# Residual-stream trunk on one core: first expert pair gathered with the selection as the stationary operand, embedding stores on ScalarE's queue, third weight load split by expert

## The chip, the cores and the metric

The kernel runs on 1 core of one Trainium2 chip. The metric is the device time in microseconds (us) of one execution. The profile is that of one execution; times in it are counted from the start of its span.

## The reference, cut to what matters

The trunk has two layers. Each normalises the residual stream `h` (512 tokens of 1024 values, float32), runs attention, adds a mixture of experts and a gated per-layer embedding:

```python
h = h + mixed @ w_out[i]
h = h + hier_moe(rmsnorm(h, g_moe[i]), w_rg[i], ..., w_gate[i], w_up[i], w_down[i])
gate = jax.nn.sigmoid((rmsnorm(h, g_ple[i]) @ w_pg[i]).astype(jnp.float32))
h = h + (gate * (p[i] @ w_pe[i]).astype(jnp.float32)).astype(h.dtype)
```

`hier_moe` picks one of 4 groups of experts for each token and two of the 8 experts in it. There are 32 experts. Each has a gate, an up and a down matrix of 1024 x 256 values, which are 1 MB each in float32:

```python
for e in range(N_EXPERTS):
    hid = jax.nn.silu(t @ w_gate[e]) * (t @ w_up[e])
    y = y + combine[:, e:e + 1] * (hid @ w_down[e]).astype(jnp.float32)
```

## The kernel before

All tensors live in two large SBUF regions, `low` and `high`, which are cut into pieces whose use changes by stage; `bank` is PSUM, and `ps(b)` is its bank b (128 x 512 float32). Every engine runs its own program, and semaphores order them. The change lies in the stretch from the output projection of a layer to the first expert pair. That stretch comes once a layer: about 326 to 368 us in the first and 978 to 1020 us in the second.

**Experts in pairs.** Experts are taken two at a time, 16 pairs a layer (pairs 0 to 15), with 64 slots for tokens each. `w_pair` is a ring of three buffers of 6 MB, one pair's gate, up and down weights each. Pair 0 goes to buffer 0, pair 1 to buffer 1 and pair 2 to buffer 2. From pair 3 on, SyncE's queue issues the gate and up load of pair n + 3 when TensorE is through with the gate and up product of pair n (`gu_done`, L482 and L483), and the down load when its down product is (`dn_done`, L486). SyncE's queue is served in the order in which it is written, and a wait in it holds everything behind it.

**The start of the queue.** Behind the output projection (`wo_done`) the queue of SyncE issues the three loads of pair 1, then four stores of the per-layer embeddings to DRAM (`emb_rows`, L502; one for each tile of 128 tokens, each waiting for ScalarE's two evictions into `emb_new`), then waits until all four have landed, and only then issues the three loads of pair 2. It has to wait, since `emb_new` (4 tiles of 1024 words) lies in the buffer that pair 2 is loaded to. ScalarE evicts the embeddings from PSUM at L988, eight halves a layer, with two small exponentials for the router between them (L996, L1000).

**The first pair's tokens.** For pairs 1 to 15 the tokens of a pair are gathered from DRAM by GpSimd's queue (L706) and turned by TensorE (L1937). For pair 0 TensorE picks them by a product instead: `pick` is a selection matrix (tokens by slots, 4 tiles of 128 x 128, with the norm factor in it), made by VectorE (L1409, L1411) from the ranks. `first_tokens` (L1941) multiplies it with `h`, and the result comes out turned, with the model dimension on the partitions:

```python
for c in range(DC):          # 8
    for t in range(NT):      # 4
        last = pe.matmul(ps(c // 4, P, off=(c % 4) * P),
                         h[:, t].rearrange("p (q c) -> p q c", c=DC)[:, :, c], pick[:, t], ...)
```

The first operand of `pe.matmul` behind the output is the stationary one, the next the moving one. Here `h` is stationary, and its 128 columns for one c lie 8 words (32 bytes) apart; `pick` moves, 128 columns. VectorE then multiplies with the norm's gain into `xgT` (L1438, called `gained`), twice, and pair 0's gate and up product starts (L1962, 16 `matmul` calls of 512 columns, two experts side by side in the array).

A float32 `matmul` call shows as two instructions of TensorE and two weight loads in the trace; a `transpose` call shows as one.

Of the kernel before, what the change touches and what calls it, by code (L numbers as in the profile page):

```python
# [24 lines left out]
def _program(nc, io, out):  # L25
# [25 lines left out]
    DE = io["w_gate"].shape[3]  # L51
    EC = DE // P
    SLOT = 64
    PAIRS = NE // 2
# [36 lines left out]
    h = cut(0, NT, D)  # L91
    ARENA = NT * D
# [56 lines left out]
    emb_new = cut(ARENA + (PC + 2) * D, NT, D)  # L149
    assert ARENA + (PC + 2) * D <= ARENA + W_UP  # L150
# [106 lines left out]
    def ps(b, n=512, off=0, lo=0, hi=P):  # L257
        return bank[lo:hi, b, off:off + n]
# [61 lines left out]
    emb_stored, emb_in = Signal("emb_stored", 16 * NT), [Signal(f"emb_in{t}", 16, 16, h_in[t]) for t in range(NT)]  # L320
# [3 lines left out]
    pick_ready = Signal("pick_ready", 1)  # L324
    sel_ready, tok_done, tok_ready = Signal("sel_ready", 1), Signal("tok_done", 1), Signal("tok_ready", 1)
# [4 lines left out]
    gu_in = [Signal(f"gu_in{b}", 2 * 16 * (uses[b] - (b == (PAIRS - 1) % RING))) for b in range(RING)]  # L330
    dn_in = [Signal(f"dn_in{b}", 16 * uses[b]) for b in range(RING)]
# [20 lines left out]
    back_in = [Signal(f"back_in{t}", 16) for t in range(NT)]  # L352
# [6 lines left out]
    fin_eps = nc.alloc_semaphore("fin_eps")  # L359
# [55 lines left out]
    def up_tile(u, b, what):  # L415

        first = {"q": (8, 1), "kv": (9, 1), "q_turn": (10, 0), "k_turn": (11, 0)}[what]
        t, odd = divmod(u - first[0], 2)
        return t if b == first[1] and not odd and 0 <= t < NT else None

    with nc.Block() as block:
# [3 lines left out]
        def _(sp):  # L425
# [32 lines left out]
            for L in range(DEPTH):  # L458
# [89 lines left out]
                def load_back(t):  # L548
                    sp.dma_start(back[t], y_rows.rearrange("(a t p) d -> t p a d", a=2, p=P)[t]).then_inc(back_in[t].sem, 16)
# [30 lines left out]
        def _(pool):  # L580
            step = Steps(pool, pool_step)
            made = nc.alloc_semaphore("made")
            pool.memset(ident[:], 0.0).then_inc(made, 1)
            pool.memset(sb_mask[:], 0.0).then_inc(made, 1)
            pool.memset(mla_mask[:], 0.0).then_inc(made, 1)
            pool.memset(before_b[:], 1.0).then_inc(made, 1)
            pool.wait_ge(made, 4)
            pool.affine_select(out=ident[:], in_=ident[:], compare_op=ALU.not_equal, fill=1.0, base=0,
                               pattern=[[-1, P]], channel_multiplier=1).then_inc(made, 1)

            pool.affine_select(out=sb_mask[:], in_=sb_mask[:], compare_op=ALU.is_gt, fill=-BIG, base=0,
                               pattern=[[-1, P]], channel_multiplier=1).then_inc(made, 1)

            pool.memset(mla_mask[0:CHUNK, CHUNK:P], -BIG).then_inc(made, 1)

            pool.affine_select(out=before_b[:], in_=before_b[:], compare_op=ALU.is_gt, fill=0.0, base=0,
                               pattern=[[1, P]], channel_multiplier=-1).then_inc(made, 1)
            pool.wait_ge(made, 8)
            pool.tensor_copy(ident_b[:], ident[:]).then_inc(made, 1)
            pool.memset(ones[:], 1.0).then_inc(made, 1)  # L600
            pool.memset(ones_b[:], 1.0).then_inc(made, 1)
            pool.memset(minus_half[:], -0.5).then_inc(made, 1)
            pool.memset(eps_lat[:, 0:1], EPS / MLA_SCALE ** 2).then_inc(made, 1)
            pool.memset(eps_lat[:, 1:2], EPS).then_inc(made, 1)
            pool.memset(xtra_i[:], 0).then_inc(made, 1)
            pool.memset(xtra_f[:], 0.0).then_inc(made, 1)
            pool.memset(zeros, 0.0).then_inc(made, 1)
            pool.iota(expert_no[:], [[1, NE]], base=0, channel_multiplier=0,
                      allow_small_or_imprecise_dtypes=True).then_inc(made, 1)
            pool.iota(pair_slot[:], [[1, P]], base=0, channel_multiplier=0,  # L610
                      allow_small_or_imprecise_dtypes=True).then_inc(made, 1)
            pool.iota(row_no[:], [[S, 2], [P, NT]], base=1, channel_multiplier=1,
                      allow_small_or_imprecise_dtypes=True).then_inc(made, 1)
            pool.iota(thresh[:], [[SLOT, 7]], base=SLOT, channel_multiplier=0,
                      allow_small_or_imprecise_dtypes=True).then_inc(made, 1)
            pool.iota(xtra_no[:], [[1, 16]], base=0, channel_multiplier=0,
                      allow_small_or_imprecise_dtypes=True).then_inc(made, 1)
            for k in range(ROPE // 2):
                freq = np.float32(10000.0) ** (-np.float32(2 * k) / np.float32(ROPE))
                pool.memset(inv_freq[:, k:k + 1], float(freq)).then_inc(made, 1)  # L620
            pool.wait_ge(made, 22 + ROPE // 2)
# [169 lines left out]
            for t in range(NT):  # L791
                pool.wait_ge(squared.sem, squared.at(DEPTH, t + 1))
                pool.tensor_scalar(ms[:, t:t + 1], ms[:, t:t + 1], EPS, None, ALU.add).then_inc(fin_eps, 1)
                pool.wait_ge(fin_eps, t + 1)
                pool.tensor_tensor(rstd[:, 12 + t:13 + t], ms[:, t:t + 1], minus_half[:, 0:1], ALU.pow).then_inc(fin_root.sem, 1)
# [3 lines left out]
        def _(act):  # L799
# [8 lines left out]
            for L in range(DEPTH):  # L808
# [193 lines left out]


# [102 lines left out]
        def _(dve):  # L1106
# [42 lines left out]
            for L in range(DEPTH):  # L1149
# [261 lines left out]
                dve.tensor_tensor(pick.rearrange("p t (e s) -> p (t e) s", e=2), sel_prod[:, 0], sel_prod[:, 1], ALU.add).then_inc(pick_ready.sem, 1)  # L1411
# [144 lines left out]
                def from_memory(t):  # L1556

                    dve.wait_ge(back_in[t].sem, back_in[t].at(L, 16))
# [83 lines left out]
        def _(pe):  # L1642
            pe.wait_ge(const_ready.sem, 1)

            for L in range(DEPTH):
# [454 lines left out]
```

## Time and profile before

| | |
|---|---|
| time, median of 3 runs | 1336.44 us |
| lowest and highest | 1333.17 and 1339.2 us |
| the profiled execution, its own time | 1333.99 us |
| its span | 1332.2 us |
| TensorE busy | 1170.5 us, 88% |
| VectorE busy | 518.3 us, 39% |
| ScalarE busy | 374.1 us, 28% |
| GpSimd busy | 215.0 us, 16% |
| moved by DMA | 290.63 MB, mean 218 GB/s |

The busy shares are averages over stages with different limits. A change in one stage is worth what it moves there: which wait ends last has to be read from that stretch. The profile's 40 slices of 33.3 us show the stages; the timeline shows single instructions, and the rows by stretch show how busy each engine and the DMA were in it. Line numbers in rows (L1946) are those of the kernel before.

### The profile page before, as it was taken

What the parts mean: (1) busy time and instruction counts of PE and PEld (TensorE: products, weight loads), DVE (VectorE), ACT (ScalarE), POOL (GpSimd) and SP (SyncE); (2) the same over time, 40 slices, a digit from 0 to 9 for tenths busy, and PEclk for the clock granted to TensorE, in tenths of its full rate; (3) what the DMA queues carried; (4) which work ended last, traced back from release to release, by engine and by line L of the source; (5) the groups of instructions that cost most, each with busy time, mean ns of one, the idle gap of its engine ahead of it and who ended that gap; (6) DMA issues with size and microseconds to landing.
All of it is one profiled execution on the core that took longest, in us unless ns stands there. A gap on an engine that the chain in (4) does not pass through costs nothing.

```text
span 1332.2 us, 15016 instructions
## 1 busy us (share of the span) xinstructions
PE 1170.5 (88%) x5772; PEld 698.9 (52%) x5772; DVE 518.3 (39%) x1027; ACT 374.1 (28%) x809; POOL 215.0 (16%) x286
## 2 busy tenths in 40 slices
PE   6999888999889978887999998799998998778786
PEld 4888555555633323224878875465555333223365
DVE  6335545533521111118643454473353111111573
ACT  4335545401011111014332454462010111110342
POOL 5003420100211111000120243201002111110001
PEclk8999999999999999888999999999999999888988
DMA  8510004222999999985141100035069999999722
GB/s 257 211 68 1 0 1 174 103 119 83 378 382 421 421 422 420 420 349 190 63 146 68 68 0 1 27 148 205 32 234 366 400 419 421 421 421 418 290 79 79
DMA packets 70768, 290.63 MB, mean 218 GB/s; under 512 B 17081, under 2 KB 18105, under 8 KB 46896
## 3 DMA queue, kind: packets, MB, share of 16 engines
q1 hardware_dynamic: 62064, 274.06, 51.6%
q0 software_dynamic: 8640, 15.71, 3.2%
q8 instruction: 41, 0.67, 0.2%
q14 instruction: 23, 0.19, 0.0%
HBM read 275.10 MB, written 30.41 MB: 229 GB/s over the span
## 4 chain that ended last, share of the span: by engine, by line
PE 63%; DVE 13%; DMA 13%; ACT 6%; SPq 3%; issue 2%; POOL 0%; DVEq 0%; ACTq 0%; POOLq 0%
PE bank L1962 12%; DMA low<-in_w_up 9%; PE bank L1876 8%; PE bank L1704 7%; PE bank L1979 5%; PE bank L2063 5%; PE bank L1680 4%; PE bank L1717 3%; PE bank L1668 3%; DMA high<-in_w_up 3%; PE bank L1728 3%; PE bank L1798 2%; PE bank L1946 2%; PE bank L1790 2%; ACT high L970 2%
## 5 line engine op out<-in xcount | busy, mean ns | idle before, releaser
L1445 DVE TENSOR_TENSOR high<-high,bank 128x256 f32<-128x256 f32 x32 | 19.4, 605 | 265.0 <-ACT high L1007 265.0
L1962 PE MATMUL bank<-low,high 128*64 128x512 f32 x384 | 94.9, 651 | 22.3 <-DMA low<-in_w_up 20.6
L1876 PE MATMUL bank<-low,high 128*128 128x512 f32 x256 | 113.2, 595 | 0.0
L1979 PE MATMUL bank<-low,high 128*64 128x512 f32 x352 | 83.8, 619 | 12.0 <-ACT high L1009 12.0
L679 POOL TENSOR_TENSOR low<-low 128x128 f32<-128x128 f32 (+3 forms) x64 | 65.6, 1043 | 135.9 <-DVE low L1267 135.9
L1962 PE MATMUL bank<-low 128*64 128x512 f32 x320 | 74.1, 617 | 12.6 <-DMA low<-in_w_up 12.6
L1007 ACT ACTIVATE high<-bank 128x256 f32<-128x256 f32 x32 | 12.3, 383 | 230.0 <-PE bank L1962 230.0
L1876 PEld LDWEIGHTS bank<-low,high 128*128 128x128 f32 x256 | 47.4, 190 | 53.9 <-issue 53.9
L1962 PEld LDWEIGHTS bank<-low,high 128*64 128x64 f32 x384 | 31.7, 150 | 83.4 <-issue 83.4
L1452 DVE COPY high<-bank 128x512 f32<-128x512 f32 x32 | 22.1, 691 | 121.7 <-PE bank L1979 121.7
L2063 PE MATMUL bank<-g_hi,x_hi 128*128 128x512 f32 x128 | 55.4, 433 | 13.2 <-DVE x_lo L1504 13.2
L706 POOL DMA_INDIRECT low<-x_rows,tok_i x30 | 31.1, 1036 | 217.8 <-PE bank L1937 188.7
L814 ACT ACTIVATE junk<-low 128x1024 bf16<-128x1024 f32 x24 | 25.4, 1056 | 128.1 <-DVE low L1337 89.2
L751 POOL DMA_INDIRECT y_rows<-high,row_i x30 | 30.2, 1006 | 189.7 <-DVE high L1452 180.3
L845 ACT ACTIVATE w_hi<-low 128x512 fp32r<-128x512 f32 (+1 forms) x64 | 35.3, 558 | 83.9 <-PE bank L1704 62.2
L1962 PEld LDWEIGHTS bank<-low 128*64 128x64 f32 x320 | 24.6, 141 | 59.9 <-issue 49.1
L1979 PEld LDWEIGHTS bank<-low,high 128*64 128x64 f32 x352 | 25.9, 141 | 55.7 <-issue 45.8
L1012 ACT ACTIVATE high<-bank 128x512 f32<-128x512 f32 x32 | 19.1, 597 | 125.8 <-PE bank L1979 125.8
L2063 PE MATMUL bank<-g_hi,x_lo 128*128 128x512 f32 x128 | 53.7, 419 | 0.0
L2063 PE MATMUL bank<-g_lo,x_hi 128*128 128x512 f32 x128 | 53.5, 418 | 0.0
L1267 DVE TENSOR_TENSOR_SCAN low<-low,ones 128x128 f32<-128x128 f32 (+3 forms) x64 | 49.2, 811 | 6.9 <-ACT low L910 6.9
L1704 PE MATMUL bank<-x_hi,w_hi 128*128 128x512 f32 x128 | 49.8, 389 | 0.0
(280 smaller groups left out, 2318.0 us busy)
## 6 DMA issues: line engine op xcount, KB each, us to landing
low<-in_w_down SPq DMA_DIRECT2D x22, 2048.0 KB, 24.9
low<-in_w_gate SPq DMA_DIRECT2D x20, 2048.0 KB, 22.2
low<-in_w_up SPq DMA_DIRECT2D x20, 2048.0 KB, 27.5
high<-in_w_gate SPq DMA_DIRECT2D x10, 2048.0 KB, 22.7
high<-in_w_up SPq DMA_DIRECT2D x10, 2048.0 KB, 27.9
high<-in_w_down SPq DMA_DIRECT2D x10, 2048.0 KB, 28.4
low<-in_w_in SPq DMA_DIRECT2D x6, 2048.0 KB, 13.0
low<-in_w_out SPq DMA_DIRECT2D x2, 4096.0 KB, 12.9
```

Source lines behind the costliest of these rows:

```text
L679: pool.tensor_tensor(take[:, u % 2, s, S - n:S], take[:, u % 2, s, S - n:S], stay[:, u % 2, s, S - n + 1:S + 1], ALU.mult).then_inc(sb_w.s ...
L845: act.activation(unit_high(k), unit_weights(k), ACT.Copy).then_inc(hi_ready.sem, 1)
L1267: dve.tensor_tensor_scan(run, run, ones[:, 0:1].to_broadcast([P, n]), 1.0, ALU.mult, ALU.mult).then_inc(sb_scan.sem, 1)
L1668: last = pe.matmul(ps(t), x[:, c, t * P:(t + 1) * P], w[:, c], start=(c == 0 and j == 0), stop=(c == DC - 1 and j == 2))
L1680: last = pe.matmul(ps(t, n), x[:, c, t * P:(t + 1) * P], w, start=(first and j == 0), stop=(final and j == 2))
L1704: last = pe.matmul(ps(4 + m % 4), w[:, c], x[:, 4 * ch + c], start=(ch == 0 and c == 0 and i == 0), stop=(ch == 1 and c == 3 and i == 2))
L1717: pe.matmul(ps(banks + s, n), q(m, s, qb), k(m, s, n), start=True, stop=False)
L1728: last = pe.matmul(ps(to, P, off=qb * P, lo=HD * s, hi=HD * (s + 1)), v[:, kb, hd * HD:(hd + 1) * HD], w[:, u % 2, s, kb * P:(kb + 1) * P] ...
L1876: last = pe.matmul(ps(2 * (k % 2) + kind), oT[kind][:, m, t * P:(t + 1) * P], w_o[:, c, half * HALF:(half + 1) * HALF], start=(m == 0), st ...
L1962: last = pe.matmul(ps(2 + b, lo=SLOT * e, hi=SLOT * (e + 1)), xgT[b][:, c, SLOT * e:SLOT * (e + 1)], w_gu[2 * slot + e][:, :, c], start=(c ...
L1979: last = pe.matmul(ps(6 + half, lo=SLOT * e, hi=SLOT * (e + 1)), hidT[b][:, j, SLOT * e:SLOT * (e + 1)], w_dn[2 * slot + e][:, j, half * H ...
L2063: last = pe.matmul(ps(6 + k % 2), x[:, c, t * P:(t + 1) * P], w[:, c, cols], start=(c == 0 and j == 0), stop=(c == DC - 1 and j == 2))
```

## The change

The operands of `first_tokens` change places, and the result is turned afterwards. Four of its eight 128 x 128 pieces go out of PSUM through ScalarE, four through VectorE, into the new tile `tok_first` (1024 words):

```diff
-                    pe.wait_ge(pick_ready.sem, pick_ready.at(L, 1))
-                    for c in range(DC):
+                    pe.wait_ge(sel_ready.sem, sel_ready.at(L, 2))
+                    for g in range(2):
                         for t in range(NT):
-                            last = pe.matmul(ps(c // 4, P, off=(c % 4) * P), h[:, t].rearrange("p (q c) -> p q c", c=DC)[:, :, c], pick[:, t],
+                            last = pe.matmul(ps(2 + g), pick[:, t], h[:, t].rearrange("p (q c) -> p c q", c=DC)[:, 4 * g:4 * g + 4],
                                              start=(t == 0), stop=(t == NT - 1))
-                        if c % 4 == 3:
-                            last.then_inc(g_flip.sem, 1)
+                        last.then_inc(first_rows.sem, 1)
+                    for g in range(2):
+                        pe.wait_ge(first_out[g].sem, first_out[g].at(L, 1))
+                        for c in range(4 * g, 4 * g + 4):
+                            last = pe.transpose(ps(g, P, off=(c % 4) * P), tok_first[:, c * P:(c + 1) * P], ident[:])
+                        last.then_inc(g_flip.sem, 1)
```

ScalarE's eviction of the first half comes behind its last embedding, VectorE's of the second half ahead of `gained(0, 0)`:

```diff
+                act.wait_ge(first_rows.sem, first_rows.at(L, 1))
+                act.activation(tok_first[:, 0:HALF], ps(2), ACT.Copy).then_inc(first_out[0].sem, 1)
...
                 for b in range(2):
                     dve.wait_ge(x_stored[b].sem, x_stored[b].at(L, 16 * NT // 2))
+                dve.wait_ge(first_rows.sem, first_rows.at(L, 2))
+                dve.tensor_copy(tok_first[:, HALF:D], ps(3)).then_inc(first_out[1].sem, 1)
                 gained(0, 0)
```

The embedding stores move to ScalarE's queue, right behind the two evictions of a tile. `emb_new` shrinks from four tiles to two, so that ScalarE has to wait for the store of tile t - 2 before it writes tile t. The two tiles lie in the half of pair 2's buffer that holds its first expert:

```diff
-    emb_new = cut(ARENA + (PC + 2) * D, NT, D)
-    assert ARENA + (PC + 2) * D <= ARENA + W_UP
+    emb_new = cut(ARENA + (PC + 2) * D, 2, D)
+    assert (PC + 4) * D <= EXPERT
+    tok_first = cut(XT + 2 * D, D)
...
+                    t = k // 2
                     act.wait_ge(emb_done.sem, emb_done.at(L, k + 1))
-                    act.activation(emb_new[:, k // 2, (k % 2) * HALF:(k % 2 + 1) * HALF], ps(k % 4), ACT.Copy).then_inc(emb_out.sem, 1)
+                    if t >= 2:
+                        act.wait_ge(emb_stored[t % 2].sem, emb_stored[t % 2].at(L, 16 * (t // 2)))
+                    act.activation(emb_new[:, t % 2, (k % 2) * HALF:(k % 2 + 1) * HALF], ps(k % 4), ACT.Copy).then_inc(emb_out.sem, 1)
+                    if k % 2:
+                        act.wait_ge(emb_out.sem, emb_out.at(L, k + 1))
+                        act.dma_start(emb_v[t], emb_new[:, t % 2]).then_inc(emb_stored[t % 2].sem, 16)
```

SyncE's queue loads pair 2 in six pieces of 1 MB instead of three of 2 MB, second expert first, and waits for the stores only ahead of the first expert:

```diff
                 load_gate_up(1, 1)
                 load_down(1, 1)
-                emb_v = emb_rows.rearrange("(t p) d -> t p d", p=P)
-                for t in range(NT):
-                    sp.wait_ge(emb_out.sem, emb_out.at(L, 2 * (t + 1)))
-                    sp.dma_start(emb_v[t], emb_new[:, t]).then_inc(emb_stored.sem, 16)
-                sp.wait_ge(emb_stored.sem, emb_stored.at(L, 16 * NT))
-                load_gate_up(2, 2)
-                load_down(2, 2)
...
+                load_one(2, 2, 1)
+                for b in range(2):
+                    sp.wait_ge(emb_stored[b].sem, emb_stored[b].at(L, 16 * NT // 2))
+                load_one(2, 2, 0)
```

The semaphores of pair 2's buffer count the added pieces. Beside this, some semaphores are shared, which moves no instruction: the four of the loads of `back` become three, GpSimd's own of the setup and of the last norm become its general step counter, and `pick_ready` becomes the second count of `sel_ready`.

TensorE around the first pair, before (L1986 finds the tokens' numbers, L1946 is the selection, L1962 pair 0's gate and up product, L1937 the turn of pair 1's tokens):

```order
L1911 MATMUL bank<-low 128x512 x2
L1986 MATMUL bank<-low,high 128x32 x8
L1946 MATMUL bank<-high,low 128x128 x32
L1990 UNCONDITIONAL_BRANCH
L1990 ISA
L1956 ISA
L1962 MATMUL bank<-low,high 64x512 x16
```

And in the changed kernel:

```order
L1930 MATMUL bank<-low 128x512 x2
L2009 MATMUL bank<-low,high 128x32 x8
L1965 MATMUL bank<-low,high 128x512 x8
L1971 MATMUL bank<-ident,low 128x128 x8
L2013 UNCONDITIONAL_BRANCH
L2013 ISA
L1979 ISA
L1985 MATMUL bank<-low,high 64x512 x16
```

The 32 products of 128 columns became 8 of 512 columns and 8 transposes, at the same place.

ScalarE at the embeddings, in the changed kernel (L999 evicts an embedding half, L1002 stores a tile, L1010 and L1014 are the router's exponentials, L1019 the first half of `tok_first`):

```order
L822 ACTIVATE junk,ms<-low 128x1024 x4
L999 ACTIVATE low<-bank 128x512 x2
L1002 DMA emb_rows<-low 128x1024
L999 ACTIVATE low<-bank 128x512 x2
L1002 DMA emb_rows<-low 128x1024
L1010 ACTIVATE low<-low 128x4x4
L999 ACTIVATE low<-bank 128x512 x2
L1002 DMA emb_rows<-low 128x1024
L999 ACTIVATE low<-bank 128x512
L1014 ACTIVATE top_w<-top_w 128x4
L999 ACTIVATE low<-bank 128x512
L1002 DMA emb_rows<-low 128x1024
```

Before, the same evictions and exponentials stood in this order with no DMA between them.

SyncE's queue from pair 1's loads on, before:

```order
L482 DMA high<-in_w_gate 128x2x2048
L483 DMA high<-in_w_up 128x2x2048
L486 DMA high<-in_w_down 128x2x2048
L502 DMA emb_rows<-low 128x1024 x4
L482 DMA low<-in_w_gate 128x2x2048
L483 DMA low<-in_w_up 128x2x2048
L486 DMA low<-in_w_down 128x2x2048
```

And in the changed kernel:

```order
L487 DMA high<-in_w_gate 128x2x2048
L488 DMA high<-in_w_up 128x2x2048
L491 DMA high<-in_w_down 128x2x2048
L507 DMA low<-in_w_gate 128x2048
L508 DMA low<-in_w_up 128x2048
L509 DMA low<-in_w_down 128x2048
L507 DMA low<-in_w_gate 128x2048
L508 DMA low<-in_w_up 128x2048
L509 DMA low<-in_w_down 128x2048
```

The stores have left this queue, and half of pair 2's bytes stand ahead of the wait for them.

## Rows read from the trace of the kernel before

**Rows 1.** The page, part 2: GB/s, 40 slices of 33.3 us.

```profile
GB/s 257 211 68 1 0 1 174 103 119 83 378 382 421 421 422 420 420 349 190 63 146 68 68 0 1 27 148 205 32 234 366 400 419 421 421 421 418 290 79 79
```

**Rows 2.** Timeline of TensorE, 462 to 600 us: start, us, engine, line, operation; in brackets idle time before and what ended it.

```profile
569.11 9.89 PE L1962 MATMUL bank<-low,high 128*64 128x512 f32 x32 [4.46 <-DMA low<-in_w_up]
```

**Rows 3.** Timeline of the DMA queue of SyncE, 318 to 390 us.

```profile
329.09 12.98 SPq L502 DMA_DIRECT2D emb_rows<-low  x4
351.77 0.38 SPq L482 DMA_DIRECT2D low<-in_w_gate  x1
...
367.95 0.40 SPq L482 DMA_DIRECT2D low<-in_w_gate  x1
...
385.48 0.37 SPq L482 DMA_DIRECT2D high<-in_w_gate  x1
```

**Rows 4.** Busy time by stretch; the last three columns are granted clock, DMA share, GB/s.

```profile
core 0: us, PE busy (x) PEld busy (x) DVE busy (x) ACT busy (x) POOL busy (x), PEclk, DMA share, GB/s
350.00:354.00 4.00, 4.00 (x19) 4.00 (x18) 0.69 (x1) 0.00 (x0) 0.63 (x1) 1.00 0.71 189
...
368.00:372.00 4.00, 0.81 (x9) 0.58 (x6) 0.69 (x2) 1.67 (x2) 2.36 (x2) 1.00 0.80 264
386.00:388.00 2.00, 1.44 (x9) 0.62 (x9) 1.47 (x3) 0.38 (x1) 0.81 (x1) 1.00 0.87 227
387.00:569.00 182.00, 154.47 (x712) 58.44 (x712) 30.09 (x50) 24.93 (x44) 25.27 (x25) 0.96 1.01 419
1002.00:1006.00 4.00, 4.00 (x19) 4.00 (x18) 0.69 (x1) 0.00 (x0) 0.42 (x1) 1.00 0.52 121
1021.00:1023.00 2.00, 0.00 (x0) 0.00 (x0) 0.00 (x0) 1.41 (x2) 1.42 (x2) 1.00 0.95 283
1037.00:1041.00 4.00, 3.25 (x20) 1.75 (x20) 1.72 (x3) 0.77 (x2) 1.03 (x1) 1.00 0.93 357
```

**Rows 5.** Timeline of all engines, 340 to 368 us.

```profile
343.45 0.69 DVE L1411 TENSOR_TENSOR high<-high 128x512 f32<-128x512 f32 x1
...
344.26 15.35 PEld L1946 LDWEIGHTS bank<-high,low 128*128 128x128 f32 x64 [0.19 <-issue]
344.29 15.51 PE L1946 MATMUL bank<-high,low 128*128 128x128 f32 x64
...
359.84 0.69 DVE L1438 TENSOR_TENSOR high<-bank,g_norm 128x512 f32<-128x512 f32 x1 [6.84 <-PE bank L1946]
...
360.67 7.09 PE L1962 MATMUL bank<-low,high 128*64 128x512 f32 x32 [0.88 <-DVE high L1438]
```

**Rows 6.** Timeline of TensorE, 296 to 344 us.

```profile
296.49 1.04 PE L1651 MATMUL bank<-ident,high 128*128 128x128 f32 x8
...
331.86 5.40 PE L1911 MATMUL bank<-low 128*128 128x512 f32 x12
...
342.21 1.97 PE L1986 MATMUL bank<-low,high 128*128 128x32 f32 x16 [1.12 <-DVE high L1404]
```

**Rows 7.** The chain that ended last, in order of time: start us, us, what.

```profile
44.28 43.52 PE bank L1704 x192
```

**Rows 8.** The instructions of L1946 alone, by stretch, columns as in rows 4 without DVE, ACT and POOL.

```profile
346.50:349.50 3.00, 3.00 (x15) 3.00 (x13) 0.50 1.01 415
350.00:353.00 3.00, 3.00 (x15) 3.00 (x14) 1.00 0.72 183
```

**Rows 9.** Timeline of ScalarE, 326 to 368 us.

```profile
330.35 0.60 ACT L988 ACTIVATE low<-bank 128x512 f32<-128x512 f32 x1 [2.00 <-PE bank L1911]
...
337.29 0.60 ACT L988 ACTIVATE low<-bank 128x512 f32<-128x512 f32 x1 [1.12 <-PE bank L1911]
...
341.13 0.60 ACT L988 ACTIVATE low<-bank 128x512 f32<-128x512 f32 x1 [2.11 <-PE bank L1911]
```

**Rows 10.** DMA issues (KB each, median us to landing).

```profile
emb_rows<-low SPq DMA_DIRECT2D x8, 512.0 KB, 15.7
...
low<-x_rows,tok_i POOLq DMA_INDIRECT x30, 8.4
```

More of the change, by code:

```diff
@@ L319, in _program @@
     emb_done, emb_out = Signal("emb_done", 2 * NT), Signal("emb_out", 2 * NT)
-    emb_stored, emb_in = Signal("emb_stored", 16 * NT), [Signal(f"emb_in{t}", 16, 16, h_in[t]) for t in range(NT)]
+    emb_stored, emb_in = [Signal(f"emb_stored{b}", 16 * NT // 2) for b in range(2)], [Signal(f"emb_in{t}", 16, 16, h_in[t]) for t in range(NT)]
     r_done, r_out = Signal("r_done", NT), Signal("r_out", 1)
@@ L323, in _program @@
     memb_ready, rank_done = Signal("memb_ready", 1), Signal("rank_done", 1)
-    pick_ready = Signal("pick_ready", 1)
-    sel_ready, tok_done, tok_ready = Signal("sel_ready", 1), Signal("tok_done", 1), Signal("tok_ready", 1)
+    first_rows = Signal("first_rows", 2)
+    first_out = [Signal(f"first_out{g}", 1) for g in range(2)]
+    sel_ready, tok_done, tok_ready = Signal("sel_ready", 2), Signal("tok_done", 1), Signal("tok_ready", 1)
     slots_ready = Signal("slots_ready", 1)
@@ L329, in _program @@
     uses = [len(range(b, PAIRS, RING)) for b in range(RING)]
-    gu_in = [Signal(f"gu_in{b}", 2 * 16 * (uses[b] - (b == (PAIRS - 1) % RING))) for b in range(RING)]
-    dn_in = [Signal(f"dn_in{b}", 16 * uses[b]) for b in range(RING)]
+    halves = [int(b == 2) for b in range(RING)]
+    gu_in = [Signal(f"gu_in{b}", 2 * 16 * (uses[b] - (b == (PAIRS - 1) % RING) + halves[b]), 2 * 16 * halves[b]) for b in range(RING)]
+    dn_in = [Signal(f"dn_in{b}", 16 * (uses[b] + halves[b]), 16 * halves[b]) for b in range(RING)]
     last_in = [Signal(f"last_in{k}", 2 * 16) for k in range(2)]
@@ L351, in _program @@
     y_zeroed = nc.alloc_semaphore("y_zeroed")
-    back_in = [Signal(f"back_in{t}", 16) for t in range(NT)]
+    back_in = [Signal(f"back_in{b}", 16 * (1 + (b == 1))) for b in range(3)]
+    BACK = ((0, 16), (1, 16), (2, 16), (1, 32))
     w_g_in = [Signal("w_g_left", 16), Signal("w_g_right", 16)]
@@ L419, in up_tile @@
         return t if b == first[1] and not odd and 0 <= t < NT else None
+    emb_v = emb_rows.rearrange("(t p) d -> t p d", p=P)
     with nc.Block() as block:
@@ L498, in _, with load_one @@
                 load_down(1, 1)
[L499 to L505 removed]
+                def load_one(n, b, x):
+                    one = w_pair[b][:, x]
+                    sp.dma_start(one[:, 0:DC * DE], gate_v[L * PAIRS + n][:, x]).then_inc(gu_in[b].sem, 16)
+                    sp.dma_start(one[:, DC * DE:2 * DC * DE], up_v[L * PAIRS + n][:, x]).then_inc(gu_in[b].sem, 16)
+                    sp.dma_start(one[:, 2 * DC * DE:EXPERT], down_v[L * PAIRS + n][:, x]).then_inc(dn_in[b].sem, 16)
+                load_one(2, 2, 1)
+                for b in range(2):
+                    sp.wait_ge(emb_stored[b].sem, emb_stored[b].at(L, 16 * NT // 2))
+                load_one(2, 2, 0)
                 with sp.Fori(0, PAIRS // 6) as i:
@@ L581, in _ @@
             step = Steps(pool, pool_step)
[L582 to L587, printed above, removed]
+            pool.memset(ident[:], 0.0).then_inc(step.add(0), 1)
+            pool.memset(sb_mask[:], 0.0).then_inc(step.add(0), 1)
+            pool.memset(mla_mask[:], 0.0).then_inc(step.add(0), 1)
@@ L588, in _ @@
+            pool.memset(before_b[:], 1.0).then_inc(step.add(0), 1)
+            step.wait(0)
             pool.affine_select(out=ident[:], in_=ident[:], compare_op=ALU.not_equal, fill=1.0, base=0,
-                               pattern=[[-1, P]], channel_multiplier=1).then_inc(made, 1)
+                               pattern=[[-1, P]], channel_multiplier=1).then_inc(step.add(0), 1)
             pool.affine_select(out=sb_mask[:], in_=sb_mask[:], compare_op=ALU.is_gt, fill=-BIG, base=0,
-                               pattern=[[-1, P]], channel_multiplier=1).then_inc(made, 1)
@@ L594, in _ @@
-            pool.memset(mla_mask[0:CHUNK, CHUNK:P], -BIG).then_inc(made, 1)
+                               pattern=[[-1, P]], channel_multiplier=1).then_inc(step.add(0), 1)
+            pool.memset(mla_mask[0:CHUNK, CHUNK:P], -BIG).then_inc(step.add(0), 1)
             pool.affine_select(out=before_b[:], in_=before_b[:], compare_op=ALU.is_gt, fill=0.0, base=0,
-                               pattern=[[1, P]], channel_multiplier=-1).then_inc(made, 1)
-            pool.wait_ge(made, 8)
-            pool.tensor_copy(ident_b[:], ident[:]).then_inc(made, 1)
@@ L600, in _ @@
[L600 to L607, printed above, removed]
+                               pattern=[[1, P]], channel_multiplier=-1).then_inc(step.add(0), 1)
@@ new lines, in _ @@
+            step.wait(0)
+            pool.tensor_copy(ident_b[:], ident[:]).then_inc(step.add(0), 1)
+            pool.memset(ones[:], 1.0).then_inc(step.add(0), 1)
+            pool.memset(ones_b[:], 1.0).then_inc(step.add(0), 1)
+            pool.memset(minus_half[:], -0.5).then_inc(step.add(0), 1)
+            pool.memset(eps_lat[:, 0:1], EPS / MLA_SCALE ** 2).then_inc(step.add(0), 1)
+            pool.memset(eps_lat[:, 1:2], EPS).then_inc(step.add(0), 1)
+            pool.memset(xtra_i[:], 0).then_inc(step.add(0), 1)
@@ L608, in _ @@
+            pool.memset(xtra_f[:], 0.0).then_inc(step.add(0), 1)
+            pool.memset(zeros, 0.0).then_inc(step.add(0), 1)
             pool.iota(expert_no[:], [[1, NE]], base=0, channel_multiplier=0,
-                      allow_small_or_imprecise_dtypes=True).then_inc(made, 1)
+                      allow_small_or_imprecise_dtypes=True).then_inc(step.add(0), 1)
             pool.iota(pair_slot[:], [[1, P]], base=0, channel_multiplier=0,
-                      allow_small_or_imprecise_dtypes=True).then_inc(made, 1)
+                      allow_small_or_imprecise_dtypes=True).then_inc(step.add(0), 1)
@@ L612, in _ @@
             pool.iota(row_no[:], [[S, 2], [P, NT]], base=1, channel_multiplier=1,
-                      allow_small_or_imprecise_dtypes=True).then_inc(made, 1)
+                      allow_small_or_imprecise_dtypes=True).then_inc(step.add(0), 1)
             pool.iota(thresh[:], [[SLOT, 7]], base=SLOT, channel_multiplier=0,
-                      allow_small_or_imprecise_dtypes=True).then_inc(made, 1)
+                      allow_small_or_imprecise_dtypes=True).then_inc(step.add(0), 1)
             pool.iota(xtra_no[:], [[1, 16]], base=0, channel_multiplier=0,
-                      allow_small_or_imprecise_dtypes=True).then_inc(made, 1)
+                      allow_small_or_imprecise_dtypes=True).then_inc(step.add(0), 1)
@@ L618, in _ @@
             for k in range(ROPE // 2):
                 freq = np.float32(10000.0) ** (-np.float32(2 * k) / np.float32(ROPE))
-                pool.memset(inv_freq[:, k:k + 1], float(freq)).then_inc(made, 1)
-            pool.wait_ge(made, 22 + ROPE // 2)
+                pool.memset(inv_freq[:, k:k + 1], float(freq)).then_inc(step.add(0), 1)
+            step.wait(0)
             pool.sem_inc(const_ready.sem, 1)
@@ L792, in _ @@
                 pool.wait_ge(squared.sem, squared.at(DEPTH, t + 1))
-                pool.tensor_scalar(ms[:, t:t + 1], ms[:, t:t + 1], EPS, None, ALU.add).then_inc(fin_eps, 1)
-                pool.wait_ge(fin_eps, t + 1)
+                pool.tensor_scalar(ms[:, t:t + 1], ms[:, t:t + 1], EPS, None, ALU.add).then_inc(step.add(0), 1)
+                step.wait(0)
                 pool.tensor_tensor(rstd[:, 12 + t:13 + t], ms[:, t:t + 1], minus_half[:, 0:1], ALU.pow).then_inc(fin_root.sem, 1)
@@ L1410, in _ @@
                                      weigh.rearrange("p k e -> p (k e)").unsqueeze(2).to_broadcast([P, 4 * NT, SLOT]), ALU.mult))
-                dve.tensor_tensor(pick.rearrange("p t (e s) -> p (t e) s", e=2), sel_prod[:, 0], sel_prod[:, 1], ALU.add).then_inc(pick_ready.sem, 1)
+                dve.tensor_tensor(pick.rearrange("p t (e s) -> p (t e) s", e=2), sel_prod[:, 0], sel_prod[:, 1], ALU.add).then_inc(sel_ready.sem, 1)
                 dve.wait_ge(g_exp.sem, g_exp.at(L, 1))
```

5 lines of the change are left out of this document (2 added, 3 removed).

## The prediction, made before the changed kernel ran

> **What bounds the kernel now.** Read first the page's strip of GB/s: in each layer's expert stage (slices 11 to 18 and 31 to 38) the DMA rises to 420 GB/s and holds it, and nowhere else [rows 1]. That says that the weights may be the bound there. TensorE's timeline late in the stage confirms it: the last pair's gate and up product starts behind an idle time of 4.46 us that a weight load ended [rows 2]. TensorE waits for the queue there, so its own speed is worth nothing at the end of the stage. What counts is when the queue gets its work and how often it runs dry before.
>
> The queue's timeline shows where. The four embedding stores are issued between 329.09 and 342.07 us behind pair 1's loads; pair 2's loads leave only at 351.77, when the last store has landed. Pair 3's loads leave at 367.95, pair 4's at 385.48, each when TensorE has finished a gate and up product [rows 3]. Just at these three places the stretches show holes: 189 GB/s in 350 to 354, 264 in 368 to 372, 227 in 386 to 388, against 419 in the 182 us behind [rows 4]. After 388 the queue always has a backlog, to the last pair.
>
> So two things hold the stage's start: the first pair's chain on TensorE, which releases pair 3's load, and the stores, which release pair 2's. Either alone leaves the other.
>
> **The selection on TensorE.** Before, 64 instructions of L1946 take 15.51 us, 0.242 each, and the weight loads fill that time to 15.35 us [rows 5]. Where the stationary operand is contiguous, as in L1986, 16 such loads and products take 1.97 us, 0.123 each [rows 6]. The loads of `h` with 32 bytes between columns take twice as long, and they are the bound: at the lower clock level (granted 0.50, 1.2 GHz) 15 products of L1946 start in 3 us, just as many as at 2.4 GHz [rows 8].
>
> After, `pick` is loaded contiguously, and `h` moves: 8 calls are 16 instructions of 512 columns. What a moving operand with 32 bytes between columns costs, no row of before shows. Lower bound: it is free. Then an instruction costs what L1911's do, 5.40 us for 12, 0.45 each [rows 6], and 16 take 7.2 us. Upper bound: a column costs what it costs as a weight, 15.51 us for 64 times 128 columns, 1.9 ns; 512 columns then take 0.97 us and 16 instructions 15.5 us, no less than before. The ends are far apart, and the strided load is the row that is nearest in layout. I still take the lower end, by the pace that is asked for: the single-pass products of L1704, contiguous and also of 512 columns, take 43.52 us for 192, 0.44 ns a column [rows 7]; a float32 product asks for a column every 0.88 ns only. If the layout doubles the time of a read, as it did for the load (0.242 against 0.123), then 0.44 becomes 0.88, just what is asked. It is a choice, not a proof: if a float32 product reads each column twice, the doubling bites in full, and the first rival holds that end.
>
> The page "SBUF — State Buffer" of the Trainium skill (section "Door 1: The DMA port swizzle") says that reads run at full rate within 16-byte lines and pay for each access that crosses to a new one, so for four-byte values only short strides are free. The strided weight load agrees with it (0.242 against 0.123); applied to the moving operand it speaks against this edit, and would give the first rival's time.
>
> Products of this length feel the clock, unlike the loads before. It was low from 346.5 to 349.5 us, inside this stretch [rows 8]; that adds half of 3 us, 1.5. So the products end at 344.3 + 7.2 + 1.5 = 353.0. ScalarE's eviction and the transposes of the first half lie beside the second half's products. Behind them stand VectorE's eviction of one bank, about 0.7 (as its other operations on 512 columns of PSUM, L1438 [rows 5]), four transposes at 1.04 / 8, 0.5 us [rows 6], one gain product, 0.7, and four hand-overs, 0.2. Pair 0's product starts at 355.1 instead of 360.67: **5.5 us earlier**, 7 if the clock stays high. Pair 3's load then leaves at about 362.4.
>
> **The stores.** On ScalarE's queue each stands behind two evictions; the issue costs about 0.4 us of ScalarE's time, as SyncE's issues do [rows 3], which nobody awaits. The landing price is not shown. Bounds: 15.7 us as on SyncE's queue, behind its backlog, and 8.4 us as for GpSimd's gathers, transfers of like size that run on another queue beside the same backlog [rows 10]. I take 8.4, since a second queue is just what ScalarE's is. Then the store of tile 1, issued at 331.1 after the eviction at 330.35, lands at 339.5, and the eviction of 337.29 slips to there, 2 us, before the last one at 341.13 is due [rows 9]. That one opens the selection only together with `pick`, ready at 344.14 [rows 5]; 2.4 us of cover remain. The last store leaves at 341.9 and lands at 350.3.
>
> **The split load.** Its first half stands in the queue right behind pair 1. From about 327 on, where pair 1's loads are issued just ahead of the first store's 329.09, the queue then holds pair 1 (6.3 MB), half of pair 2 (3.1) and the stores (2.1), 11.5 MB or 27.5 us at 419 GB/s, to about 355. The stores have landed by 350.3, so the first expert joins in time and the hole at 350 closes. Pair 2's rest and two gathers last to 365, past 362.4, so that at 368 closes too, and with pair 4's load released 5.5 us earlier, at 380, that at 386.
>
> **The sum.** All bytes stay, so the queue's end moves by the holes that close: 4 (1 - 189/419) = 2.2, 4 (1 - 264/419) = 1.5, 2 (1 - 227/419) = 0.9, together 4.6 us in the first layer. In the second: 2.8 in 1002 to 1006, 0.65 in 1021 to 1023, 0.6 in 1037 to 1041 [rows 4], together 4.1. TensorE's gain of 5.5 a layer is the larger, so the queue sets it and about 1 us goes into longer waits for weights. Total 8.7 us, and perhaps a little more where stores and loads now mix; I say 9. The profiled execution took 1333.99 us, 2.4 below the median of the runs. 1333.99 - 9 = 1325.0, or **1327 us** against the median 1336.44. If only half the holes close it is 1331.5; if the queue's start packs tighter and TensorE's 7 us a layer count in full, 1322.
>
> The setup and semaphore edits cost nothing: same instructions, same order. Splitting three loads into six adds three issues of some 0.4 us on SyncE, beneath a queue of 27 us.
>
> **Rivals.** *The strided moving read costs what the strided load did.* For it: the doubling above, which the clock did not touch, so it sits in the memory. Against it: the pace of one column in 0.88 ns that a float32 product asks for. The products end at 359.8 again, the eviction, transposes and gain add 2.1 us where 0.9 stood: pair 0 starts 1.3 us later, the holes at 368 stay and the one closed at 350 only makes a larger one before pair 3. Twice 1.3 gives 1339; at exactly half rate (13.7 us) it is 1335. No measurable change.
>
> *ScalarE's stores land late.* The place is the wait of ScalarE for the store of tile t - 2. If a store takes x, the last evictions are done at about 332.5 + x, the last store lands at 332.7 + 2x, and the first expert's 3.1 MB need 9 us more. The queue reaches pair 3's load later than now once this passes 369.5, that is from x = 14 us on. At 15.7 it is 4 us a layer, 1344; at 19 it is 10 a layer, 1356. For it: the stores landed as late as that behind the backlog. Against it: the gathers' 8.4 us.
>
> The page "DMA: Bandwidth & Descriptors" of the Trainium skill (section "Issuing engines are not separate DMA queues") says that transfers of different issuing engines interleave on the same 16 DMA engines. By that the stores share with the loads instead of queueing behind them, which the gathers' 8.4 us bear out.
>
> *The gain stays on TensorE*: the holes move instead of closing, because the last store comes a few us late or pair 3 catches the queue dry. Then 2 us a layer, 1332, within what can't be told from no change.
>
> **How the numbers follow.** A measurement of this kernel can tell about 0.5%, 6.7 us, from no change. The forecast has 0.52, with its own range of 1321 to 1331; the strided read 0.31, at 1335 to 1340; late stores 0.08; the gain that stays on TensorE 0.05; 0.04 is left for a moving read dearer than the bound above. The forecast is almost all below 1329.7: faster 0.50. Same takes the strided read and the gain that stays: 0.39. Late stores and the rest: slower 0.11. The range of 1320 to 1342 leaves out late stores of over 14 us and the dearer read.
>
> **What would show it.** Right: 16 instructions of 512 columns in 7 to 9 us where 64 took 15.5; pair 0's product about 5.5 us earlier after the start of the selection; stores landing in 7 to 11 us; over 400 GB/s throughout from 332 to 388; longer idle times before late pairs' products. Wrong: 16 instructions in 13 us or more, a selection that starts later than 2.2 us after its token numbers, or a hole ahead of pair 3.

## The result and the profile after

The changed kernel takes 1339.99 us (median of 20 runs, 1336.87 to 1342.18), the kernel before 1336.75 us (median of 20 runs, 1331.91 to 1340.99). The ratio is 1.0026 with a 95% interval of 1.0015 to 1.0036: slower by 3.5 us, between 2.0 and 4.8. The forecast was 1327, its first rival 1339.

The timeline of the changed kernel, 343 to 372 us (start, us, engine, line, operation; L1965 is the selection, L1971 the transposes, L1474 VectorE's eviction, L1455 the gain, L1985 pair 0's gate and up product):

```profile
344.12 14.91 PE L1965 MATMUL bank<-low,high 128*128 128x512 f32 x16
358.85 0.62 PE L1971 MATMUL bank<-ident,low 128*128 128x128 f32 x4
...
359.17 0.69 DVE L1474 COPY low<-bank 128x512 f32<-128x512 f32 x1 [12.43 <-PE bank L1965]
...
359.91 0.66 PE L1971 MATMUL bank<-ident,low 128*128 128x128 f32 x4 [0.44 <-DVE low L1474]
360.61 0.69 DVE L1455 TENSOR_TENSOR high<-bank,g_norm 128x512 f32<-128x512 f32 x1 [0.15 <-PE bank L1971]
...
361.44 7.09 PE L1985 MATMUL bank<-low,high 128*64 128x512 f32 x32 [0.88 <-DVE high L1455]
```

These lines answer to [rows 5]. A quarter of the instructions, 16 for 64, take 14.91 us where 15.51 stood. From the selection's start to pair 0's product it is 17.32 us instead of 16.38, since the eviction and the second half's transposes now stand behind the products. The source view of L1965 has one duration for all 32 of the two layers (min, median, max in ns):

```profile
L1965 PE MATMUL bank<-low,high x32: 1097/1098/1133, 344.1 to 1014.5; 128*128 128x512 f32 x32
```

They start 0.92 us apart, at the low clock as at the high one; each product's weight load shows it in the timeline of weight loads, two starts at the low clock and two at the high one:

```profile
346.91 0.31 PEld L1965 LDWEIGHTS bank<-low,high 128*128 128x128 f32 x1 [0.61 <-issue]
347.83 0.31 PEld L1965 LDWEIGHTS bank<-low,high 128*128 128x128 f32 x1 [0.61 <-issue]
...
351.50 0.21 PEld L1965 LDWEIGHTS bank<-low,high 128*128 128x128 f32 x1 [0.71 <-issue]
352.42 0.21 PEld L1965 LDWEIGHTS bank<-low,high 128*128 128x128 f32 x1 [0.71 <-issue]
```

The stretches of L1965 alone, with the granted clock third from the end:

```profile
347.00:348.00 1.00, 1.00 (x3) 0.39 (x2) 0.50 1.02 430
348.00:349.00 1.00, 1.00 (x3) 0.39 (x2) 0.50 1.05 438
350.00:351.00 1.00, 1.00 (x2) 0.21 (x1) 1.00 1.02 434
```

The queue of SyncE, 318 to 400 us, answers to [rows 3]: the second expert's half of pair 2 right behind pair 1, the first expert's at 349.53, pair 3 at 368.73.

```profile
329.33 0.64 SPq L507 DMA_DIRECT2D low<-in_w_gate  x1
...
349.53 0.33 SPq L507 DMA_DIRECT2D low<-in_w_gate  x1
...
368.73 0.40 SPq L487 DMA_DIRECT2D low<-in_w_gate  x1
...
385.94 0.37 SPq L487 DMA_DIRECT2D high<-in_w_gate  x1
```

And the busy time by stretch, with columns as in [rows 4]:

```profile
350.00:354.00 4.00, 4.00 (x5) 0.83 (x4) 0.00 (x0) 0.60 (x1) 0.46 (x1) 1.00 1.01 424
362.00:366.00 4.00, 4.00 (x22) 1.41 (x20) 3.62 (x12) 0.00 (x0) 2.50 (x6) 1.00 0.72 301
366.00:370.00 4.00, 3.55 (x20) 1.45 (x16) 2.41 (x9) 0.00 (x0) 1.14 (x1) 1.00 0.21 31
387.00:569.00 182.00, 155.46 (x714) 59.39 (x714) 30.42 (x51) 25.05 (x44) 24.30 (x24) 0.95 1.01 419
```

The hole at 350 us is closed (424 GB/s for 189), and a larger one stands at 364 to 370: pair 2 is loaded early, and the queue then runs dry until pair 0's product releases pair 3. The bytes are the same, the wait has moved.

The stage can be read by itself. From the issue of pair 1's first load to the start of the last pair's gate and up product it was 242.6 us before (569.11 [rows 2] less 326.52) in the first layer and 242.5 in the second; after it is 243.5 and 244.0. That is 2.3 us of the 3.5. The profiled executions themselves lie 6.4 us apart by their spans, 1332.2 and 1338.6, and part of that is not the change's: in the second layer's attention, which it doesn't touch, the clock was granted 0.50 for 867 to 870 us in the one after and 1.00 in the one before, and about 2.8 us are lost there. The first experiment below, whose time is that of before, has the same low stretch. The median of 20 runs is the better measure.

The granted clock gives a lead to the rest. The mean granted clock of an execution has a median of 0.957 over the 20 runs after, and it is 0.957 again in the 12 runs of the selection alone (below) against 0.960 in 29 runs of the kernel before on the same chip. Among those 29 a clock lower by 0.001 went with about 0.7 us more, so 0.003 would be some 2 us. That is an estimate from a fit; whether the long strided products lower the clock is not shown.

### The profile page after: what moved, and what is told of

Its sections match the earlier page's. It is cut to its first block, busy times and chain, and to the rows that moved or that the text cites. A ratio compares the mean times of both kernels' runs of the same rounds, so it can differ in the third digit from the quotient of the medians.

```text
span 1338.6 us, 14876 instructions
## 1 busy us (share of the span) xinstructions
PE 1172.1 (88%) x5692; PEld 679.9 (51%) x5692; DVE 519.9 (39%) x1029; ACT 375.6 (28%) x811; POOL 216.3 (16%) x286
## 4 chain that ended last, share of the span: by engine, by line
PE 62%; DMA 14%; DVE 12%; ACT 6%; SPq 3%; issue 2%; POOL 0%; DVEq 0%; POOLq 0%; ACTq 0%
DMA low<-in_w_up 11%; PE bank L1985 10%; PE bank L1895 8%; PE bank L1723 7%; PE bank L2086 5%; PE bank L2002 5%; PE bank L1699 4%; PE bank L1736 3%; PE bank L1687 3%; PE bank L1747 3%; PE bank L1817 2%; PE bank L1965 2%; PE bank L1809 2%; SPq L487 2%; ACT high L978 2%
## 5 line engine op out<-in xcount | busy, mean ns | idle before, releaser
L2002 PE MATMUL bank<-low,high 128*64 128x512 f32 x352 | 84.1, 621 | 13.5 <-ACT high L1026 13.5
L1985 PE MATMUL bank<-low 128*64 128x512 f32 x320 | 79.9, 657 | 18.1 <-DMA low<-in_w_up 18.1
L1985 PE MATMUL bank<-low,high 128*64 128x512 f32 x384 | 84.9, 594 | 7.0 <-DMA low<-in_w_up 5.1
L1985 PEld LDWEIGHTS bank<-low 128*64 128x64 f32 x320 | 25.9, 151 | 70.0 <-issue 48.1
L1985 PEld LDWEIGHTS bank<-low,high 128*64 128x64 f32 x384 | 30.1, 137 | 59.8 <-issue 56.0
L1985 PE MATMUL bank<-high,low 128*64 128x512 f32 x192 | 47.1, 647 | 10.0 <-DMA high<-in_w_up 10.0
```

What stands on the lines that cost most here:

```text
L1985: last = pe.matmul(ps(2 + b, lo=SLOT * e, hi=SLOT * (e + 1)), xgT[b][:, c, SLOT * e:SLOT * (e + 1)], w_gu[2 * slot + e][:, :, c], start=(c ...
L2002: last = pe.matmul(ps(6 + half, lo=SLOT * e, hi=SLOT * (e + 1)), hidT[b][:, j, SLOT * e:SLOT * (e + 1)], w_dn[2 * slot + e][:, j, half * H ...
```

## The experiments

Two theories stood against each other. **A**: the moving operand's stride costs what the weight's stride had cost, so TensorE's chain is no shorter, and the queue's half of the change does its work but is worth nothing alone. **B**: the added eviction and transposes, or the stores and the split load, disturb the stage.

All times below are medians, with the ratio to the kernel before from the same chip and its 95% interval. The ratio on record is not the quotient of the two medians; the largest difference is in the contiguous moving operand, 0.9937 against a quotient of 0.9924, within the interval. "Stage" is the stretch defined above, in both layers, against 242.6 and 242.5.

**The queue's half alone.** The old selection is put back:

```diff
-                    for g in range(2):
+                    for c in range(DC):
                         for t in range(NT):
-                            last = pe.matmul(ps(2 + g), pick[:, t], h[:, t].rearrange("p (q c) -> p c q", c=DC)[:, 4 * g:4 * g + 4],
+                            last = pe.matmul(ps(c // 4, P, off=(c % 4) * P), h[:, t].rearrange("p (q c) -> p q c", c=DC)[:, :, c], pick[:, t],
```

> The change with the old selection (h strided and stationary): only the stores on ScalarE's queue and the split load are new. Theory A (the moving operand's stride undid the change; the queue's half does what it says but is worth nothing alone): the hole at 350 us closes and an equal one opens ahead of pair 3, whose load still leaves 7.3 us after pair 0's product starts, 16.4 us after the selection; time within 1 us of before, ratio 0.999 to 1.001. Theory B (the new stores and the split disturb the stage, and that is where the 3.5 us went): slower by 2.5 us or more, ratio 1.002 or above.

Measured: 1337.1 us, ratio 1.0002 (0.9986 to 1.0017); stage 242.4 and 242.3. The stretches of its profile, columns as above:

```profile
350.00:354.00 4.00, 4.00 (x18) 4.00 (x18) 0.69 (x1) 0.00 (x0) 0.26 (x1) 1.00 1.01 425
366.00:368.00 2.00, 2.00 (x14) 0.91 (x11) 1.37 (x6) 0.00 (x0) 0.29 (x1) 1.00 0.02 8
```

The hole at 350 is closed and one of 8 GB/s opens ahead of pair 3. Theory A's forecast came; B loses its half about stores and split.

**The selection alone.** The old stores and the old load of pair 2 are put back (`emb_new` has four tiles again, and ScalarE issues no store and waits for none):

```diff
-                load_one(2, 2, 1)
+                for t in range(NT):
+                    sp.wait_ge(emb_out.sem, emb_out.at(L, 2 * (t + 1)))
+                    sp.dma_start(emb_v[t], emb_new[:, t]).then_inc(emb_stored[t % 2].sem, 16)
                 for b in range(2):
                     sp.wait_ge(emb_stored[b].sem, emb_stored[b].at(L, 16 * NT // 2))
-                load_one(2, 2, 0)
+                load_gate_up(2, 2)
+                load_down(2, 2)
```

> The change with the old stores and the old load of pair 2: only the selection is new (h strided and moving, two evictions, transposes). Theory A: pair 0's product 17.3 us after the selection's start instead of 16.4, in both layers; the time is that of the change, ratio 1.001 to 1.004. Theory B: no slower than before, ratio 1.001 or less.

Measured: 1339.35 us, ratio 1.0022 (1.0008 to 1.0036); stage 244.8 and 244.3. The selection starts at 343.72 in its profile and pair 0's product at 361.06, 17.3 us later. Within the intervals this is the whole loss of the change (1.0022 for 1.0026), so the loss lies in the selection. This run alone doesn't say whether it is the strided products or what was added behind them.

**A contiguous moving operand** (flat_write). `h` moves as it lies in memory, and the two evictions write the columns in the order that the transposes want. It computes the same:

```diff
-                            last = pe.matmul(ps(2 + g), pick[:, t], h[:, t].rearrange("p (q c) -> p c q", c=DC)[:, 4 * g:4 * g + 4],
+                            last = pe.matmul(ps(2 + g), pick[:, t], h[:, t, g * HALF:(g + 1) * HALF],
...
                     for g in range(2):
                         pe.wait_ge(first_out[g].sem, first_out[g].at(L, 1))
+                    for g in range(2):
...
-                dve.tensor_copy(tok_first[:, HALF:D], ps(3)).then_inc(first_out[1].sem, 1)
+                dve.tensor_copy(tok_first.rearrange("p (c q) -> p q c", c=DC)[:, P // 2:P], ps(3).rearrange("p (q c) -> p q c", c=DC)).then_inc(first_out[1].sem, 1)
```

ScalarE's eviction is edited in the same way. Each half of `h` now holds a part of every 128 x 128 piece, so all eight transposes wait for both evictions.

> The change with a contiguous moving operand: h moves as it lies, 512 words in a row, and the two evictions put the columns in order as they write. Same result. Theory A: 16 products in 7.2 us plus 1.5 for the lower clock, two evictions of about 0.7, pair 0's product 11.4 to 12 us after the selection's start instead of 16.4 (before) and 17.3 (the change); the holes at 350, 368 and 386 close; time 8 to 9 us below before, ratio 0.9935 (0.992 to 0.9955). Theory B (eviction, transposes and stores cost it): 16 products faster, but the time stays within 3 us of before, ratio 0.998 or above.

Measured: 1326.87 us, ratio 0.9937 (0.9918 to 0.9956); stage 238.6 and 237.8, so 4.0 and 4.7 us shorter. Its timeline in the first layer (L1972 are the transposes, L1986 is pair 0's product):

```profile
344.71 8.80 PE L1965 MATMUL bank<-low,high 128*128 128x512 f32 x16
354.81 1.07 PE L1972 MATMUL bank<-ident,low 128*128 128x128 f32 x8 [1.30 <-DVE low L1474]
356.91 7.09 PE L1986 MATMUL bank<-low,high 128*64 128x512 f32 x32 [1.04 <-DVE high L1455]
```

and in the second, where the clock stayed high:

```profile
992.79 7.10 PE L1965 MATMUL bank<-low,high 128*128 128x512 f32 x16
```

Same instructions in number and size, 7.10 us for 14.91. In the first layer they start 0.43 us apart at the high clock but 0.85 at the low one; the strided ones took 0.92 at either. Pair 0's product starts 12.2 us after the selection's start in the first layer, just past the 11.4 to 12 expected, and 10.5 in the second: the evictions that write with gaps take 1.02 and 1.05 us, not 0.7. The stretches of the first layer have no hole left but a dent of 395 GB/s:

```profile
350.00:354.00 4.00, 3.51 (x9) 1.25 (x7) 0.35 (x1) 1.05 (x1) 0.99 (x1) 1.00 1.01 426
362.00:366.00 4.00, 3.02 (x18) 1.30 (x14) 1.79 (x7) 0.31 (x1) 1.40 (x2) 1.00 0.98 395
366.00:370.00 4.00, 1.28 (x6) 0.59 (x8) 1.71 (x3) 1.74 (x3) 0.96 (x1) 0.92 0.98 406
```

Theory B falls with it: two evictions, eight transposes and the stores are all still there, and the evictions even take longer.

**The same with the old queue.** The contiguous selection, together with the edit of the selection alone.

> As flat_write, but with the old stores and the old load of pair 2. Theory A, and the prediction's claim that either half alone leaves the other: pair 3's load leaves about 5 us earlier, but pair 2's load ends at 368 as before, so only the holes at 368 and 386 close: 2.4 us in the first layer, 1.3 in the second, ratio 0.997 (0.996 to 0.9985). If TensorE alone were the bound: ratio 0.9925, 10 us.

Measured: 1332.85 us, ratio 0.9972 (0.9958 to 0.9987); stage 240.7 and 240.2, 1.9 and 2.3 us shorter (2.4 and 1.3 were expected: the sum holds within 0.5 us, the second layer's share doesn't). Pair 3's load leaves at 363.88, but pair 2's had left at 353.79 only. So by the ratios 3.7 us come from the contiguous selection and some 5 more from the queue's half, which gave nothing when it was alone.

**The order put right by the transposes** (flat_turn). Plain evictions, and the transposes read `tok_first` with 32 bytes between the columns of their stationary operand:

```diff
-                            last = pe.transpose(ps(g, P, off=(c % 4) * P), tok_first[:, c * P:(c + 1) * P], ident[:])
+                            last = pe.transpose(ps(g, P, off=(c % 4) * P), tok_first.rearrange("p (q c) -> p c q", c=DC)[:, c], ident[:])
```

> The change with a contiguous moving operand, as flat_write, but with plain evictions; the order of columns is put right by the transposes, whose stationary operand then has 32 bytes between columns. Same result. If the stride costs a weight load of a transpose what it cost the selection's (double: 0.25 us a transpose instead of 0.13), the eight take 2.0 us instead of 1.1, against evictions of 0.7 instead of 1.05: pair 0's product 10.8 to 11.4 us after the selection's start where the clock is high (flat_write 10.5). Since the queue sets the end, the time is that of flat_write within noise, ratio 0.992 to 0.996.

Measured: 1326.07 us against 1333.75, ratio 0.9939 (0.9918 to 0.9959); stage 237.0 and 237.0. Its transposes, first layer:

```profile
351.63 1.13 PE L1972 MATMUL bank<-ident,low 128*128 128x128 f32 x8 [0.97 <-DVE low L1474]
```

1.13 us for eight, not 2.0: here the expectation was off. A load is longer in the source view (median 192 ns against 140 in flat_write), but the eight together take 0.97 us, 0.12 each, where the selection's strided loads took 0.242 each. Why the same stride costs so differently in the two isn't shown. Pair 0's product starts 10.24 us after the selection's start, 0.3 earlier than at best in flat_write; the time is the same within the intervals. Its stages are 5.6 and 5.5 us shorter than before, more than the forecast's holes add up to; each is the stage of one profiled execution, and the excess of about 1 us isn't explained.

**Smaller steps.** The change with `c=2` and with `c=4` in the moving operand, so that 8 and 16 bytes lie between its columns:

```diff
-h[:, t].rearrange("p (q c) -> p c q", c=DC)[:, 4 * g:4 * g + 4]
+h[:, t].rearrange("p (q c) -> p c q", c=2)[:, g]
```

```diff
+h[:, t].rearrange("p (q c) -> p c q", c=4)[:, 2 * g:2 * g + 2]
```

> The change with 8 bytes between the moving columns instead of 32 (it leaves the tokens of the first pair in a wrong order, so the output is another). If a read pays only when it leaves a 16-byte line, so that two columns share one: 0.44 to 0.48 us a product, 7.2 us for 16. If any gap between columns costs the full price: 0.92 us a product.

> The change with 16 bytes between the moving columns instead of 32 (again another output). By lines of 16 bytes each column is on its own line as at 32 bytes: 0.92 us a product. If the cost grows with the distance: about 0.6 to 0.7 us.

Measured, second layer's selection of 8 bytes and of 16, from their timelines:

```profile
995.00 7.44 PE L1965 MATMUL bank<-low,high 128*128 128x512 f32 x16
```

```profile
998.93 14.62 PE L1965 MATMUL bank<-low,high 128*128 128x512 f32 x16
```

With 8 bytes the products start 0.45 us apart, hardly more than with none (0.43); with 16 bytes 0.90, all but the 0.92 of 32. From 16 to 32 bytes the cost hardly grows. That fits a price that is there or not by whether two columns share 16 bytes; steps between 8 and 16 weren't tried. The page "SBUF — State Buffer" of the Trainium skill (section "Door 1: The DMA port swizzle") says that SBUF has lines of 16 bytes and that two hits in a line are needed for full bandwidth, and both runs agree. It also gives four float32 values as how far one can stride for free; a step of exactly four, the 16 bytes here, is not free by the measurement, 0.90 us against 0.43. Each is one run, 1328.4 and 1339.53 us, and both leave the first pair's tokens in another order, so their outputs are others.

**One pass.** `h` and `pick` are read as bfloat16, as the upper halves of the same words, in the same places:

```diff
+pe.matmul(ps(2 + g), pick[:, t].bitcast(bf16).rearrange("p (s w) -> p s w", w=2)[:, :, 1], h[:, t].bitcast(bf16).rearrange("p (q c w) -> p c q w", c=DC, w=2)[:, 4 * g:4 * g + 4, :, 1],
```

> The change with the selection in one pass: h and pick are read as bfloat16, the upper halves of the same words, 32 bytes between the moving columns as in the change (less exact tokens for the first pair). If each read costs 0.9 ns and a float32 product reads every column twice: 8 products of 0.46 us, 3.7 us in all. If a float32 product reads a column once at 1.8 ns, or the price is one per column: 0.92 us each, 7.4 us. If the layout cost bfloat16 nothing: 0.22 us each.

Measured, both layers' 16 products in the source view:

```profile
L1965 PE MATMUL bank<-low,high x16: 1077/1099/1101, 342.6 to 998.3; 128*128 128x512 bf16 x16
```

This is one run, 1325.06 us, and it cuts `h` and `pick` to bfloat16 in the first pair's selection. A product takes 1.10 us and they start 0.92 apart, as in float32, at half the bytes and half the passes; contiguous single-pass products of 512 columns started 0.227 apart (43.52 us for 192, [rows 7]). So with 32 bytes between columns the price was 1.8 ns for each column of the moving operand in an instruction, in float32 as in bfloat16. The notion that a float32 product reads a column twice at 0.9 ns falls, and so does a fixed factor on the instruction's own pace: it would be 2 in float32 and 4 in bfloat16.

## Why the prediction was wrong

The verdict "faster" and the range's middle were wrong; the first rival came out (1339 for 1339.99). Two of the signs named for being wrong came: 16 instructions in 14.91 us, over 13, and a hole ahead of pair 3. Point by point:

- **What bounds the kernel**: right. The two things that hold the stage's start were the first pair's chain and the stores, and either alone left the other: with a contiguous `h`, the selection alone gave 3.7 us, the queue's half alone nothing, both together 8.4 (0.9937). That this was so in the change as made could not show, since its selection was no faster.
- **The moving operand's price**: wrong, and this is the step that failed. The prediction took the lower bound, 0.45 us a product and 7.2 for 16, against the row nearest in layout; measured were 0.92 and 14.91. The upper bound stood in it with its price, 0.97 and 15.5. The reason given, that a doubling of 0.44 ns would hide beneath the 0.88 that a float32 product asks for, took the wrong quantity: it doubled the fastest pace of a contiguous read. The selection's strided load took 1.9 ns a column [rows 5], and the moving operand takes nearly the same, 1.8 ns, in one pass as in two. The rows had said so in another way: L1946 kept its pace when the clock halved [rows 8].
- **The clock**: half right. It was low for about 3 us early in the selection of the change, but with the strided operand that cost the selection nothing; with the contiguous one it cost 1.7 us in the first layer of flat_write (8.80 against 7.10) and did not come in flat_turn.
- **What stands behind the products**: near. It was put at 2.1 us; it is 2.4 from the last product's end to pair 0's product, with the four transposes at 0.66 for 0.5.
- **The stores on ScalarE's queue**: right. They landed in a median of 8.2 us (8.4 taken), the last of them let the first expert's load go at 349.53 (350.3 taken), and ScalarE waited for one by 2.60 us where 2 were named, without reaching the selection. The line is from the changed kernel's timeline of ScalarE, with its wait in brackets:

```profile
339.34 0.60 ACT L999 ACTIVATE low<-bank 128x512 f32<-128x512 f32 x1 [2.60 <-DMA emb_rows<-low]
```

- **The split load and the sum**: right where the selection is fast. 4.6 and 4.1 us were worked out from the holes; flat_write's stage is 4.0 and 4.7 shorter, the same sum, and its ratio of 0.9937 is near the forecast's 0.9929 (1327 for 1336.44). In the change itself the hole moved to pair 3, as the rival said.
- **The size of the loss**: the rival's 1339 is right in part by luck. It put pair 0's product 1.3 us later a layer, 2.6 in all; it is 0.94 and 0.95 later after the selection's start, 1.9 in all. The runs show 3.5 (2.0 to 4.8), the stages of the profiled execution 2.3. The rest isn't resolved; the lower granted clock, by estimate some 2 us, is of a size to fill it. The rival's other figure, 13.7 us at half rate, isn't twice its own 7.2: that is 14.4, and gives about 1336.7 instead of 1335.

## What to carry to other kernels

Swapping the operands of a product moves a stride, it does not remove it: count the column reads with a stride before and after. Here they were 64 times 128 and 16 times 512, the same 8192 at nearly the same price (a strided transpose escaped it, so the count is a warning and not a law). Take away the stride from what TensorE reads in bulk (contiguous `h`, columns reordered on the small result, by an eviction or by a transpose's stationary operand), and the same edit gives some 8 us (ratios 0.9937 and 0.9939). And where a stage's start hangs on two things, a test of one alone says little: the queue's half measured 1.0002 alone and some 5 us beside a fast selection.

## What the runs showed of the hardware

Products of 512 float32 columns started 0.92 us apart with 32 bytes between the moving columns, 0.90 with 16, 0.45 with 8 and 0.43 with columns side by side. With 32 bytes it was the same 0.92 in bfloat16, and at a granted clock of 0.50 (1.2 GHz) as of 1.00 (2.4 GHz), where contiguous products went from 0.43 to 0.85. Eight transposes whose stationary operand has 32 bytes between columns took 1.13 us, against 1.07 with none, although the same stride had bound the selection's weight loads (0.242 us each). Stores of 512 KB landed in a median of 8.2 us from ScalarE's queue, against 15.7 behind SyncE's weight loads. VectorE's and ScalarE's evictions that write with gaps took 1.02 and 1.05 us for 512 columns where plain ones take 0.69 and 0.60.
